# Bounce copies of the expert weights stored as three runs of 128 x 2048; gMLP routing-table writes issued group by group

**Trace summary.** The page is one execution under the profiler, slowest core; times in us unless marked ns, Lnnn a source line. Parts: engine busy times, 40 slices in busy tenths (PEclk is TensorE's granted clock), DMA queues, the critical chain, the costliest instruction groups (busy, mean ns, idle before and its releaser), DMA issues.

```text
span 1983.6 us, 26096 instructions; the slowest of 8 cores (1941.8 to 1983.6 us)
## 1 busy us (share of the span) xinstructions
PE 1251.6 (63%) x9655; PEld 768.0 (39%) x9655; DVE 1210.8 (61%) x2519; ACT 644.9 (33%) x1255; POOL 547.2 (28%) x642
## 2 busy tenths in 40 slices
PE   1588868886137655665269978878792285767600
PEld 1344444443025444443135434434441163545400
DVE  3346666765428664564386767766676275658579
ACT  1345545543112222221224435433431131223133
POOL 2131101121335443333001111212123253545245
PEclk9879989997568787878589999989896588889855
DMA  9989998789959999989978889899879789989896
GB/s 162 190 177 124 103 129 117 118 121 90 106 95 255 260 265 243 234 209 220 214 145 154 138 165 143 139 160 133 143 106 161 177 229 279 253 234 248 243 287 236
DMA packets 115783, 357.40 MB, mean 180 GB/s; under 512 B 33702, under 2 KB 33702, under 8 KB 110645
## 3 DMA queue, kind: packets, MB, share of 16 engines
q0 software_dynamic: 74064, 194.72, 61.8%
q1 hardware_dynamic: 41578, 160.85, 27.5%
HBM read 449.25 MB, written 160.58 MB: 307 GB/s over the span
## 4 chain that ended last, share of the span: by engine, by line
DMA 41%; PE 25%; DVE 25%; issue 4%; ACT 2%; POOL 1%; SPq 1%; another core or an unknown queue 0%; DVEq 0%; POOLq 0%; ACTq 0%
DMA sb_W<-moe_w 13%; PE bank L925 6%; DMA sb_W<-ys 6%; DMA ys<-sb_hT,sb_slots 5%; PE bank L678 4%; DMA xd<-sb_hT 4%; DMA tab<-sb_tokid,sb_idx 3%; DMA sb_A<-adaP 3%; DMA sb_W<-attn_w_qkvP 2%; PE bank L1028 2%; PE bank L939 2%; DVE sb_x L1853 2%; PE bank L775 2%; DMA sb_Z<-gmlp_b_out 2%; DMA ys<-sb_Z,sb_slots 1%
## 5 line engine op out<-in xcount | busy, mean ns | idle before, releaser
L925 PE MATMUL bank<-sb_hT,sb_W 128*128 128x256 bf16 x1984 | 273.1, 298 | 170.9 <-DMA sb_W<-moe_w 170.9
L925 PEld LDWEIGHTS bank<-sb_hT,sb_W 128*128 128x128 bf16 x1984 | 206.0, 107 | 210.4 <-issue 173.8
L1662 DVE TENSOR_SCALAR sb_hT<-bank,sb_H 128x256 bf16<-128x256 f32 x256 | 127.0, 539 | 200.2 <-PE bank L907 198.8
L1214 ACT ACTIVATE sb_hT<-bank,sb_H 128x256 bf16<-128x256 f32 x256 | 130.1, 561 | 284.0 <-PE bank L907 284.0
L1878 POOL TENSOR_TENSOR sb_rstdt<-sb_mvt,sb_eps_t 128x1 f32<-128x1 f32 x48 | 8.9, 186 | 523.9 <-DVE sb_mvt L1431 523.9
L1028 PE MATMUL bank<-sb_W,sb_Z 128*128 128x512 bf16 x512 | 131.2, 403 | 0.0
L1224 ACT ACTIVATE sb_R<-bank 128x512 f32<-128x512 f32 x64 | 38.2, 597 | 280.0 <-PE bank L925 280.0
L980 PE MATMUL bank<-sb_x,sb_Z 128*128 128x512 bf16 x512 | 124.9, 388 | 5.0 <-ACT sb_Z L1137 2.7
L2000 POOL DMA_INDIRECT sb_hT<-xh,sb_slots x64 | 67.8, 1060 | 207.9 <-PE bank L907 109.3
L991 PE MATMUL bank<-sb_x,sb_Z 128*128 128x512 bf16 x512 | 121.7, 381 | 4.0 <-DMA sb_x<-gmlp_w_inP 4.0
L907 PE MATMUL bank<-sb_ident,sb_hT 128*128 128x128 bf16 x512 | 46.8, 235 | 116.0 <-DMA sb_hT<-xh,sb_slots 107.7
(11 more groups left out here) (276 smaller groups left out, 2782.8 us busy)
## 6 DMA issues: line engine op xcount, KB each, us to landing
wb<-moe_w POOLq DMA_DIRECT2D x38, 1536.0 KB, 22.2
sb_W<-wb SPq DMA_DIRECT2D x36, 1536.0 KB, 14.3
sb_W<-moe_w POOLq DMA_DIRECT2D x26, 1536.0 KB, 31.0
sb_W<-ys SPq DMA_DIRECT2D x64, 512.0 KB, 12.7
sb_A<-adaP POOLq DMA_DIRECT2D x30, 512.0 KB, 9.5
sb_x<-xin SPq DMA_DIRECT2D x16, 512.0 KB, 10.0
xd<-sb_x SPq DMA_DIRECT2D x16, 512.0 KB, 14.1
sb_x<-gmlp_w_inP POOLq DMA_DIRECT2D x8, 1024.0 KB, 26.2
```

The source lines that it names most:

```text
L925: ins = pe(pe.queue.matmul(banks[b][:, f * 256:(f + 1) * 256], wgu[:, k, fc:fc + 128], hTe[i][:, k, :], start=(k == 0), stop=(k == 7)))
L1214: ins = act(act.queue.activation(out=hTe[e % 2][:, k, :], in_=banks[0][:, k2 * 256:(k2 + 1) * 256], func=AF.Identity, scale=H1[haff][:, k: ...
L1662: ins = dve(dve.queue.tensor_scalar(out=hTe[e % 2][:, k, :], in0=banks[1][:, k2 * 256:(k2 + 1) * 256], scalar1=H1[haff_i][:, k:k + 1], sca ...
```

**Starting point.**

| what | value |
|---|---|
| time, median of 3 runs (lowest to highest) | 1981.41 us (1971.91 to 1985.91) |
| profiled execution: its own time / span of its slowest core | 1984.63 us / 1983.6 us |
| cores, shortest to longest span | 1941.8 to 1983.6 us |
| busy: PE, DVE, ACT, POOL | 63%, 61%, 33%, 28% |
| DMA engines: bytes moved, mean rate | 357.40 MB, 180 GB/s |
| chain that ended last: DMA, PE, DVE | 41%, 25%, 25% |
| largest item of that chain | DMA sb_W<-moe_w 13% |

**Reference program.**

```python
for i in range(DEPTH):                                   # DEPTH = 2
    h = x * (1 + sc_m) + sh_m
    y = sliding_window_sink_attention(h, ...) if i % 2 == 0 else chunked_spatial_gating(h, ...)
    x = layer_norm(DEEPNORM_ALPHA * x + (1 + gt_m) * y, post_ln_g[i, 0], post_ln_b[i, 0])
    h = x * (1 + sc_f) + sh_f
    y = hierarchical_moe(h, ...)                         # see below
    x = layer_norm(DEEPNORM_ALPHA * x + (1 + gt_f) * y, post_ln_g[i, 1], post_ln_b[i, 1])

# hierarchical_moe, per token: top-1 of 4 groups, top-2 of its 8 experts
gu = jnp.einsum('td,edf->tef', t, w_gate_up[g])          # (T,EPG,2F), D = 1024, F = 256
gate, up = jnp.split(gu, 2, axis=-1)
act = jax.nn.silu(gate) * up * combine[:, g, :, None]
y = y + jnp.einsum('tef,efd->td', act, w_down[g])
```

**Patch.** The DRAM copy of a cast expert changes from one row of 6144 numbers (12,288 bytes) per partition to three runs, each of 128 rows of 2048 numbers (4,096 bytes). Where the copy is written and read, the views change with it; what lies in SBUF afterwards is the same. In layer 1 the table writes of a whole group of tiles are issued in one tile's turn; those of layer 0 keep their turns.

```diff
-    wb_d = nc.dram_tensor("wb", [2, NE, 128, 6144], BF16, kind="Internal").ap()
+    wb_d = nc.dram_tensor("wb", [2, NE, 3, 128, 2048], BF16, kind="Internal").ap()
...
             def cast(l, ex):
-                pool(pool.queue.dma_start(out=pieces(wb_d[l, ex], 3), in_=rows_of(wmoe_d[l, ex]))).then_inc(*cast_w.next(l, ex))
+                pool(pool.queue.dma_start(out=rows_of(wb_d[l, ex]), in_=rows_of(wmoe_d[l, ex]))).then_inc(*cast_w.next(l, ex))
...
-            def put_turn(u):
+            def put_turn(l, u):
                 g = GROUP_OF[u]
                 t0, n = GROUPS[g]
-                return t0 + n + 1 + ((u - t0) // (1, 1, 2, 4, 4)[g])
+                return t0 + n + 1 + (0 if l else (u - t0) // (1, 1, 2, 4, 4)[g])
             def put(l, t):
                 for u in range(NT):
-                    if put_turn(u) == t:
+                    if put_turn(l, u) == t:
...
                 if ex in CAST[l]:
                     s, v = wslot(l, ex)
                     sp.wait_ge(*cast_w.at(l, ex))
-                    sp(sp.queue.dma_start(out=v, in_=wb_d[l, ex])).then_inc(*ld_wb[s].next(l, ex))
+                    sp(sp.queue.dma_start(out=pieces(v, 3), in_=rows_of(wb_d[l, ex]))).then_inc(*ld_wb[s].next(l, ex))
```

**After the run.** The edit saved 1.0% of the run time.

The changed kernel took 1961.28 us in the median, beside 1980.54 us for the kernel before: a ratio of 0.990, 95% interval 0.9852 to 0.9948. Measured again later in more rounds, the same change gave 0.9958 (0.9928 to 0.9987). The two intervals overlap between 0.9928 and 0.9948; the likeliest size of the gain is about half a per cent, some 8 to 12 us.

The account below looks back on a forecast made before the run. The prediction took the expert stages to be held by TensorE's waits for float32 loads, which share 16 DMA engines with the copied loads. Sum: 1981.4 - 25 + 15 + 3 = 1974 us, range 1932 to 2012.

Parts of the forecast that it names:

- 25 us gained by turns between the queues: Expert stages: with smaller copied-load packets, engines taking turns by packet land float32 loads earlier; gain put at 25 us.
- 15 us lost to packet cost: Copied loads: smaller packets cost more per byte, 29 us of engine time over 36 loads, 15 of it on the path.
- 3 us lost to grouped table writes: gMLP: up to 8 GpSimd writes in one turn may hold back a reciprocal root; most hides, 3 us counted.
- a sixth to a fifth of TensorE's 170.9 us of waiting goes, 28 to 34 us: Expert stages: float32 loads, on which TensorE waits, land earlier if engines take turns by packet; 28 to 34 us saved.
- a copied load costs 5.8 instead of 5.0 us of all engines: Copied loads of 1.57 MB: smaller packets cost 0.8 us more each, 29 us of engine time over 36 loads.
- grouped puts cost 3 us, and the table is ready no sooner: gMLP: grouped table writes on GpSimd cost 3 us; the last groups keep their turns, so the table comes no sooner.
- The way to the other side: Layer 0: bound by engines' total time, turns bring nothing, whole 29 us packet cost shows, near 2010 us; slower by over 1%: 0.25.

**Why the prediction came out right in size and wrong in its terms.**

The forecast was 1974 us, 0.4% under the kernel before, from three terms: 25 us gained by turns between the queues, 15 us lost to packet cost, 3 us lost to grouped table writes. The kernel measured 0.990 of the time before at first and 0.996 in more rounds. The sum was near by luck: the two large terms did not show, the third left out that the writes land sooner, and the place where the chain of waits does change was not in it.

**The main cause.** The change is worth little because TensorE's waits for float32 loads stay as they were, 150.8 us before and 149.6 and 149.4 in two profiles with the change (means of the eight cores). The one part of the gain that the runs locate lies between the last table write of layer 1 and the load of the table: 21.9 us before, 17.3 and 19.1 with the change, so 3 to 5 us of some 8 to 12. Counted from the gMLP's last product it is 1 to 3 us (51.6, then 48.5 and 50.7), as the last write is issued 2 us later there. It is what is left of two effects: the writes were done 21.4 us after the last one's issue before and 9.9 and 10.0 with the change, but SyncE, held by its own issues, sent the table's load only 7.4 and 9.0 us after that, instead of 0.5. The rest of the gain is in no stage that repeats from profile to profile, and stays open.

**The step "a sixth to a fifth of TensorE's 170.9 us of waiting goes, 28 to 34 us" failed.** It did not go. In layer 0 alone the wait was 94.6 us before and 89.5 and 88.0 with the change, but also 89.3 with the table writes grouped and the packets left large, so hardly any of it can be put down to the packets. Smaller packets did make the copied loads yield: they land 16.5 and 17.9 us after their issue (mean of the medians of the cores that show one, two profiles) instead of 14.1. Still the float32 loads of layer 0 were not sooner: 31.0 us before, 31.0 and 31.4 with the change on one core. The reason in layer 0 is total load: the two queues already filled 97% of the engines' time, and with two thirds of the copied bytes left out there the stage fell from 396 to 403 us to 357, and the whole kernel to 0.976. Order among packets moves no bytes out of a full stage. The Trainium skill, "DMA: Bandwidth & Descriptors", section "Queues, rings and completion order", states that an engine goes round its queues packet by packet. The later landing of the copied loads agrees with it.

**The step "a copied load costs 5.8 instead of 5.0 us of all engines" failed.** It came from comparing two stretches, 19.7 and 16.9 GB/s an engine, that differ in more than packet size: the second holds stores, loads of the experts' results and rows of 2,048 bytes. In layer 0's experts a packet of a copied load of 12,288 bytes took 473 ns in the median before and one of 4,096 bytes took 159 ns with the change, on every core, so three small ones take as long as a large one. The same 30.46 MB took 33.3% of the engines' time there instead of 34.5%, and over the whole span SyncE's queue took 525 us before and 514 and 525 us in the two profiles of the change (means of the cores). Packets of 4,096 bytes cost nothing here that 12,288 do not. The same page of the Trainium skill, section "Why small descriptors are slow (HBM only)", names a fixed overhead of about 3 cycles a packet and finds joining descriptors into packets worth it only up to 256 bytes; by that rule, too, next to no cost is to be seen at 4,096, and these numbers agree.

**Of the step "grouped puts cost 3 us, and the table is ready no sooner" the second half failed.** With the writes grouped and nothing else changed, the stretch from the last write to the table's load fell from 21.9 to 14.0 us. The last two groups are issued in the turns they had; but the eight of the third group are done sooner (on one core the last four of them began at 1505 to 1509 us before, and none of them after 1490 us with the change). Right behind them in GpSimd's queue goes a float32 load of 1.5 MB, and the last writes stand behind it. Its issue was 20.4 us ahead of the last write's before and 25.5 us ahead with the writes grouped, and in both kernels the writes were done 6 to 10 us after the load's last packet. So some 5 of the 8 us go back to this load's earlier start. This is read from the order and the packets and not tested by itself. As for the cost, the gMLP stage did not slow (513 us before, 505 and 511 with the change), but the last write came 1.3 to 3.2 us later after the gMLP's last product in every kernel with grouped writes; that is near the 3 us forecast, though no run shows that a held-back reciprocal root is the reason.

**What the prediction lacked: the issue itself.** With 384 packets a load instead of 128, issuing three copied loads back to back held SyncE for 24.9 us instead of 2.2 on one core, and the broadcast of a gate row and the table's load behind them came later. In all four kernels with small packets in both layers the chain passes through this issue on every core; in those with large ones it passes through the landing of the last table write. It gives back about half of what the grouped writes won: 14.0 us with the writes alone, 17.3 to 19.1 with both. It also hides what the small packets win: with the new layout alone the writes were done after 13.5 us instead of 21.4, and the table's load still went out 22.6 us after the last write. Whether the writes land sooner by turns between the queues or because SyncE's own loads are held back is not shown.

**The way to the other side** that was named, layer 0 bound by total time so that turns bring nothing, was the true mechanism for layer 0. Its price of 29 us was wrong because the packet cost was.

Not settled: the grouped writes alone shortened their stretch by 8 us, 6 counted from the gMLP's last product, yet the kernel measured 0.9996 (0.9961 to 1.003). A gain of 0.3 to 0.4% lies at the very edge of that interval, so part of it may be lost later; no run shows where.

**What to carry to other kernels.**

Before giving one queue more turns, add up the shares of all queues in the stage: near 100%, only fewer bytes help, and leaving part of a transfer out prices that directly. Do not take a packet's cost from two stretches with different mixes of transfers; compare the same bytes in the same stretch. After cutting a transfer into more packets, look at how long its issue holds the queue's engine, and at what stands behind it. Before moving small writes on a queue, see which large transfer stands just ahead of them. Measure a stretch from an event that the change does not move. And where an effect is half a per cent, three runs can show twice its size.

**What the runs showed of the hardware.**

A DMA issue on SyncE took 0.32 us for 128 packets of 12,288 bytes and 0.37 us for 384 of 4,096 (medians of the 36 copied loads). Three in a row of 384 packets, behind stores still under way, took 16 to 28 us, over all cores and the four kernels with such packets, against 1.3 to 3.2 us for three of 128. What ends such a hold is not shown. It is not confined to small packets: the broadcast right behind the three loads took 4.5 to 9.5 us to issue in the kernel before. One load of 1.57 MB in 384 packets landed 2.3 to 5.6 us later than in 128 (means of the medians of five profiles), with no more engine time spent: 159 ns for a packet of 4,096 bytes and 473 ns for one of 12,288.
